# HGRN2 outputs: the three coarsest score products gathered in one PSUM bank and copied by ScalarE

### What does this kernel compute?

```python
cum = jnp.cumsum(lf, axis=2)                       # log decays
diff = cum[:, :, :, None] - cum[:, :, None, :]
decay = jnp.exp(jnp.where(tri[:, :, None, None], diff, -jnp.inf))
scores = jnp.einsum('bnthk,bntshk,bnshk->bnhts', qc, decay, kc)
o_intra = jnp.einsum('bnhts,bnshv->bnthv', scores, vc)
o_inter = einsum('bthk,bhkv->bthv', q * exp(cum), state)   # per chunk, state carried
o = o_intra + o_inter
```

### Which lines change?

For each block the product of level -1 is written to a bank as before. Levels 0 and 1 now multiply only the quadrants that belong to them, two and four per head, straight over the diagonal's product in the same bank. One ScalarE copy takes the bank to HA, where three masked placements of VectorE stood. VectorE's clearing of HA goes, and the copies of the outputs go from VectorE to ScalarE. ScalarE does both copies behind the exponential of level 2.

```diff
+    single = len(LEVELS) - 2
+    bank_use = lambda b, l: (single + 1) * b + max(0, l - 1)
+    score_bank = lambda b, l: K.PS[:, bank_use(b, l) % 3, :]
...
             def place(n):
                 b, l = rounds[n]
+                if l < 2:
+                    return
                 v.wait_ge(scored.sem, scored.at(n + 1))
-                if n:
+                if l == 2:
+                    v.wait_ge(coarse_copied.sem, coarse_copied.at(b + 1))
+                else:
                     v.wait_ge(placed.sem, placed.last())
...
-            def output(b):
-                v.wait_ge(summed.sem, summed.at(b + 1))
-                v.tensor_copy(K.OUTB[:, b, :], K.PS[:, 6 + b % 2, :]).then_inc(taken.sem, taken.up())
-
-            v.memset(K.HA[:, :, :], 0.0).then_inc(own.sem, own.up())
-            v.wait_ge(own.sem, own.last())
...
-                if l == 0 and b:
-                    output(b - 1)
...
         @block.scalar
         def _(act):
+            def copy_coarse(b):
+                act.wait_ge(scored.sem, scored.at(8 * b + 3))
+                if b >= 2:
+                    act.wait_ge(summed.sem, summed.at(b - 1))
+                act.activation(K.HA[:, b % 2, :], score_bank(b, 1), ACT.Copy
+                               ).then_inc(coarse_copied.sem, coarse_copied.up())
+
+            def output(b):
+                act.wait_ge(summed.sem, summed.at(b + 1))
+                act.activation(K.OUTB[:, b, :], K.PS[:, 6 + b % 2, :], ACT.Copy).then_inc(taken.sem, taken.up())
...
+                if l == 2:
+                    copy_coarse(b)
+                    if b:
+                        output(b - 1)
                 for u in ended(n - 2):
                     M.copy(act, u)
...
+            output(3)
...
         @block.tensor
...
-                    ins = pe.matmul(K.PS[:, n % 3, h * P:h * P + P], K.HK[:, s, h * P:h * P + P], right,
-                                    start=True, stop=True)
+                    if l < 0 or l >= 2:
+                        right = K.HR[:, s, h * P:h * P + P] if l >= 0 else Q[:, h, b * P:b * P + P]
+                        ins = pe.matmul(bank[:, h * P:h * P + P], K.HK[:, s, h * P:h * P + P], right,
+                                        start=True, stop=True, skip_group_check=True)
+                        continue
+                    w = LEVELS[l]
+                    for g in range(P // w):
+                        keys, queries = g * w, (g ^ 1) * w
+                        ins = pe.matmul(bank[keys:keys + w, h * P + queries:h * P + queries + w],
+                                        K.HK[:, s, h * P + keys:h * P + keys + w],
+                                        K.HR[:, s, h * P + queries:h * P + queries + w],
+                                        start=True, stop=True, skip_group_check=True)
```

More of the change, by code:

```diff
@@ L1130, in hgrn2 @@
     R = len(rounds)
+    coarse_copied = K.counted("coarse_scores_copied")
+    single = len(LEVELS) - 2
+    bank_use = lambda b, l: (single + 1) * b + max(0, l - 1)
+    score_bank = lambda b, l: K.PS[:, bank_use(b, l) % 3, :]
     M = Modulation(K, sections[6:], (3, 4, 5))
@@ L1150, in place @@
                 b, l = rounds[n]
+                if l < 2:
+                    return
                 v.wait_ge(scored.sem, scored.at(n + 1))
-                if n:
+                if l == 2:
+                    v.wait_ge(coarse_copied.sem, coarse_copied.at(b + 1))
+                else:
                     v.wait_ge(placed.sem, placed.last())
                 mask = K.MASKS[:, 1 + l, :].rearrange("p (o t) -> p o t", o=1)
-                ins = v.copy_predicated(h4(K.HA[:, b % 2, :]), mask.to_broadcast([P, 4, P]), h4(K.PS[:, n % 3, :]))
+                ins = v.copy_predicated(h4(K.HA[:, b % 2, :]), mask.to_broadcast([P, 4, P]), h4(score_bank(b, l)))
                 ins.then_inc(placed.sem, placed.up())
-            def output(b):
-                v.wait_ge(summed.sem, summed.at(b + 1))
-                v.tensor_copy(K.OUTB[:, b, :], K.PS[:, 6 + b % 2, :]).then_inc(taken.sem, taken.up())
-            v.memset(K.HA[:, :, :], 0.0).then_inc(own.sem, own.up())
-            v.wait_ge(own.sem, own.last())
             settle_modulation(K, v, 0, "ada_b0", ("mix0", "ffn0"), (2, 6))
@@ L1224, in _ @@
                     M.place(v, u)
-            output(3)
         @block.scalar
         def _(act):
+            def copy_coarse(b):
[7 more added lines that the diff above has]
+                act.activation(K.OUTB[:, b, :], K.PS[:, 6 + b % 2, :], ACT.Copy).then_inc(taken.sem, taken.up())
             for n, (b, l) in enumerate(rounds):
@@ L1251, in outputs @@
             def outputs(pe, b):
-                pe.wait_ge(placed.sem, placed.at(8 * (b + 1)))
+                pe.wait_ge(placed.sem, placed.at(single * (b + 1)))
                 if b >= 2:
@@ L1270, in _ @@
                 pe.wait_ge(qk.sem, qk.at(n + 1))
-                if n >= 3:
-                    pe.wait_ge(placed.sem, placed.at(n - 2))
-                for h in range(4):
-                    right = K.HR[:, s, h * P:h * P + P] if l >= 0 else Q[:, h, b * P:b * P + P]
-                    ins = pe.matmul(K.PS[:, n % 3, h * P:h * P + P], K.HK[:, s, h * P:h * P + P], right,
-                                    start=True, stop=True)
+                use = bank_use(b, l)
+                if use >= 3 and l not in (0, 1):
+                    last, which = divmod(use - 3, single + 1)
+                    if which:
+                        pe.wait_ge(placed.sem, placed.at(single * last + which))
+                    else:
+                        pe.wait_ge(coarse_copied.sem, coarse_copied.at(last + 1))
+                bank = score_bank(b, l)
+                for h in range(4):
+                    if l < 0 or l >= 2:
[10 more added lines that the diff above has]
+                                        start=True, stop=True, skip_group_check=True)
                 ins.then_inc(scored.sem, scored.up())
```

### Where does the old version spend its time?

The page is one execution under the profiler, slowest core; times in us unless marked ns, Lnnn a source line. Parts: engine busy times, 40 slices in busy tenths (PEclk is TensorE's granted clock), DMA queues, the critical chain, the costliest instruction groups (busy, mean ns, idle before and its releaser), DMA issues. The chain is left out here.

```text
span 2500.0 us, 31443 instructions
## 1 busy us (share of the span) xinstructions
PE 2015.4 (81%) x12959; PEld 1108.3 (44%) x12959; DVE 658.9 (26%) x1787; ACT 434.7 (17%) x813; POOL 81.8 (3%) x87
## 2 busy tenths in 40 slices
PE   6978977778799999999499967777777576768874
PEld 4843654557433333333185652222222254645552
DVE  1271037852201010101335530000000246341112
ACT  2141014531110001000214320000000044111110
POOL 0000000000000000000100000000000000011111
PEclk9988989989699999999798979999999887879998
DMA  7401269952499999999720029999999812149996
GB/s 283 104 18 51 68 235 363 353 177 93 155 385 364 407 380 398 393 388 397 276 85 18 19 101 422 421 421 420 420 419 421 332 55 89 68 182 407 409 409 242
DMA packets 178345, 665.41 MB, mean 266 GB/s; under 512 B 19948, under 2 KB 63761, under 8 KB 141332
## 3 DMA queue, kind: packets, MB, share of 16 engines
q1 hardware_dynamic: 163128, 625.49, 64.4%
q0 software_dynamic: 10944, 23.09, 2.5%
q10 hardware_dynamic: 4124, 14.72, 1.5%
HBM read 653.78 MB, written 26.23 MB: 272 GB/s over the span
## 5 line engine op out<-in xcount | busy, mean ns | idle before, releaser
L2291 PE MATMUL PS<-ring,AREA 128*64 128x512 f32 x1792 | 413.4, 603 | 128.1 <-DMA ring<-moe_w_down_in 40.3
L2031 PE MATMUL PS<-ring,AREA 128*32 128x512 f32 x4608 | 508.5, 596 | 0.8 <-DMA ring<-moe_w_up_in 0.8
L132 PE MATMUL PS<-ring,AREA 128*128 128x256 f32 (+2 forms) x1496 | 331.1, 384 | 8.8 <-PEq L88 8.0
L132 PEld LDWEIGHTS PS<-ring,AREA 128*128 128x128 f32 x1496 | 285.7, 192 | 53.0 <-issue 12.9
L2291 PEld LDWEIGHTS PS<-ring,AREA 128*64 128x64 f32 x1792 | 142.4, 138 | 362.5 <-issue 344.0
L2031 PEld LDWEIGHTS PS<-ring,AREA 128*32 128x32 f32 x4608 | 144.5, 110 | 327.3 <-issue 320.3
L132 PE MATMUL PS<-AREA 128*64 128x128 f32 (+5 forms) x616 | 130.8, 377 | 25.1 <-PEq L88 22.1
L2304 PE MATMUL PS<-ring,AREA 128*64 128x256 f32 x1024 | 119.8, 387 | 24.4 <-DMA ring<-w_gate_in 14.6
L132 PE MATMUL PS<-AREA,ring 128*128 128x512 f32 (+1 forms) x336 | 116.1, 507 | 1.8 <-PEq L88 1.1
L557 PE MATMUL PS<-IDENT,AREA 128*128 128x128 f32 x248 | 44.5, 359 | 87.4 <-PEq L88 87.4
L2304 PEld LDWEIGHTS PS<-ring,AREA 128*64 128x64 f32 x1024 | 84.0, 139 | 51.1 <-issue 18.5
(11 more groups left out here) (362 smaller groups left out, 1651.7 us busy)
## 6 DMA issues: line engine op xcount, KB each, us to landing
ring<-moe_w_gate_in SPq DMA_DIRECT2D x128, 1024.0 KB, 8.6
ring<-moe_w_up_in SPq DMA_DIRECT2D x128, 1024.0 KB, 10.0
ring<-moe_w_down_in SPq DMA_DIRECT2D x128, 1024.0 KB, 8.6
ring<-ada_w_in SPq DMA_DIRECT2D x48, 1024.0 KB, 10.2
ring<-w_gate_in SPq DMA_DIRECT2D x32, 1024.0 KB, 9.9
ring<-w_up_in SPq DMA_DIRECT2D x32, 1024.0 KB, 10.4
ring<-w_down_in SPq DMA_DIRECT2D x32, 1024.0 KB, 10.3
ring<-w_ada_in SPq DMA_DIRECT2D x24, 1024.0 KB, 8.7
```

The costliest lines, as they stand in the source:

```text
L132: ins = pe.matmul(out, left, right, start=first and i == 0, stop=last and i == len(pairs) - 1, skip_group_check=True)
L2031: ins = pe.matmul(K.PS[32 * j:32 * j + 32, bank, :], left[:, k, b * P + 32 * j:b * P + 32 * j + 32], w[i // 2][:, i % 2, half * 512:half * ...
L2291: ins = pe.matmul(K.PS[i * C:i * C + C, first_bank + half, :], left[:, (2 * c + k) * P + i * C:(2 * c + k) * P + i * C + C], pair[i][:, k, ...
```

### How long did it take before?

| | |
|---|---|
| median time, 3 runs | 2494.61 us (2490.98 to 2497.21) |
| the profiled execution's own time | 2501.82 us |
| its span in the trace | 2500.0 us |
| stretch that holds the HGRN2 outputs | about 408 to 524 us |
| 450 to 460 us: PE, DVE, ACT busy | 8.23, 9.71, 6.43 of 10 us |
| 440 to 450 us: PE, DVE, ACT busy | 6.63, 9.42, 5.64 of 10 us |
| DMA over 404 to 526 us | 348 GB/s on the mean, up to 418 GB/s |
| 530 to 540 us: DMA share | 0.25 |

### What did the forecast say?

VectorE was taken to set the phase's pace. Saving 2.6 us in each of three blocks, about 1 us in the first and 1 us for clearing HA makes 9.8 us; predicted 2485 us, range 2477 to 2491.

### Did it help?

Faster: a run takes 0.64% less time than it did.

The changed kernel takes 2479.57 us (median of 7 runs, 2476.48 to 2486.18), the kernel before 2495.60 us in the same comparison (7 runs, 2490.98 to 2502.18). The ratio is 0.9936 with a 95% interval of 0.9921 to 0.9951, so 16.0 us less, with 12.2 to 19.7 us as the interval.

What follows compares the result with a forecast made beforehand.

Steps and rivals of the forecast that it cites:

- this wait: VectorE stands still once a block, 3.48 us, until TensorE has finished the outputs, ahead of its output copy.
- the price of the quadrant products: TensorE, levels 0 and 1: full products' 1.26 us a round, plus 0.2 us for level 0 and 1.9 us for level 1.
- the wait would move to ScalarE: ScalarE's two copies and level 3's two activations follow TensorE, ending at 9.8 us; VectorE, ready at about 6.3 us, waits.
- the forecast 11.2 us: From the end of level 0's products to VectorE's end of level 3's products, against 13.8 us before.
- 2.6 us were forecast: Saving in each of three blocks, as level 3's products end at 11.2 instead of 13.8 us after level 0's.
- the 9.8 us that were forecast: Whole saving: 2.6 us in each of three blocks, about 1 us in the first, 1 us for clearing HA.
- strongest way to no gain: Quadrant products cost TensorE 2.5 us more per block than estimated, ScalarE's chain ends late, time stays at 2493 us.
- counted at 0.74 us: Each of the three placements a block taken from VectorE was counted at its duration, 0.74 us.
- the idle DMA behind the phase: DMA share of 0.25 behind the phase, taken to show that the weights don't hold the gain back.
- some 23 us: VectorE's relief: three placements a block, output copies with their waits in three blocks, and the clearing of HA.
- the terms ahead of the coarse copy: TensorE ends outputs at 4.2 us, then scores level 1, estimated 1.9 us, with 0.2 us more for level 0: 6.4 us.

### Why was the prediction right in direction and range, and too small in size?

**The main cause: VectorE no longer waits for the outputs.** Before, VectorE stood still 11.7 us in three blocks, 3.5 to 4.4 us each, ahead of its copies of the outputs. In the third and the fourth block of the kernel before:

```profile
470.41 0.69 DVE L1161 COPY AREA<-PS 128x512 f32<-128x512 f32 x1 [3.82 <-PE PS L132]
...
501.11 0.69 DVE L1161 COPY AREA<-PS 128x512 f32<-128x512 f32 x1 [4.39 <-PE PS L132]
```

With nothing changed but these copies moved to ScalarE, the phase (from ScalarE's first exponential to the next phase's first square) went from 124.2 to 110.3 us and the kernel from 2497.0 to 2480.5 us; the whole change has 109.4 us and 2479.6 us. With the rest of the change alone, the quadrants and ScalarE's copy of the gathered bank (the coarse copy), the phase was 119.4 us and the kernel took 2490.8 us. The prediction had named this wait, and forecast 2485 us, between 2477 and 2491 us.

**The step that failed: the price of the quadrant products.** The prediction said that the wait would move to ScalarE, whose coarse copy has to follow the outputs and level 1's products on TensorE, and that VectorE would wait about 3.5 us for it in each of three blocks. The chain is real: with level 1's products made five times over, they took 1.1 us more in the second block, and VectorE's wait there grew by 1.1 us. But its price was wrong. It was estimated from the full products, 1.26 us a round, with more for more instructions: about 1.5 us for level 0 and 1.9 us for level 1. The trace shows 0.69 and 0.46 us. Sixteen and 32 instructions on 64 and 32 output partitions, which stream as many columns in all, took less time than eight full ones, which took 1.13 us in stretches with a granted clock of 1.00. So the coarse copy began 4.3 us after level 0's products instead of 6.4 us, VectorE waited 0.9, 1.0 and 1.8 us, and the stretch from level 0 to level 3 took 9.2 us instead of the forecast 11.2 us (13.8 us before). That is 4.6 us saved in the second block, where 2.6 us were forecast; with 4.9 and 4.6 us in the other two, 14.1 us instead of 7.8 us. This is most of the difference between the 9.8 us that were forecast and the 17.05 us by which the work, up to the end of the last output copy, became shorter. The prediction's strongest way to no gain, that these products cost 2.5 us more a block than estimated, went the other way: they cost about 2.2 us less. The Trainium skill says in "TensorEngine Tiling (Array Packing)", section Key Properties, that different tiles can load weights and multiply in parallel; these short times agree with it.

**A smaller step: a placement is not worth its duration.** A masked placement lasts 0.73 us and was counted at 0.74 us. These are VectorE's first products of levels 1, 2, 3, 4 and 5 in the timeline of the changed kernel's first block; up to the start of level 3 VectorE places nothing between them, from there on once a round:

```profile
408.74 0.42 DVE L1198 TENSOR_TENSOR AREA<-AREA 128x256 f32<-128x256 f32 x1
...
411.48 0.42 DVE L1198 TENSOR_TENSOR AREA<-AREA 128x256 f32<-128x256 f32 x1
...
414.22 0.42 DVE L1198 TENSOR_TENSOR AREA<-AREA 128x256 f32<-128x256 f32 x1
...
417.38 0.42 DVE L1198 TENSOR_TENSOR AREA<-AREA 128x256 f32<-128x256 f32 x1
...
420.54 0.43 DVE L1198 TENSOR_TENSOR AREA<-AREA 128x256 f32<-128x256 f32 x1
```

A round takes 2.74 us without and 3.16 us with a placement: 0.42 us. Instructions of VectorE overlap at their ends, and without a placement the next differences start some 0.1 us after the last product ended, because they wait for it. By this estimate twelve placements are 5.0 us, and the clearing is 0.9 us; VectorE's new waits ahead of level 3 take 3.7 us of that. The 2.2 us left over are near the 2.7 us by which the work of the whole change is shorter than with the output copies alone moved (109.48 to 106.75 us).

**A step that missed: the weights do hold something back.** The prediction took the idle DMA behind the phase as a sign that they would not. In the shorter phase the transfers averaged 390 GB/s (349 GB/s over the phase before): 408 GB/s from 430 to 499 us, and 347 GB/s, with the DMA engines still busy throughout, while the last two loads were issued. That issue ended 0.5 us ahead of the next phase and held the boundary 2.6 us behind the last output copy. With these two loads issued in a later phase the gap was 0.4 us. This gave back 2.2 us of the 17.05 us by which the work became shorter.

**What was luck.** The two larger misses go opposite ways: the chain was cheaper than its price, and the weights took part of that back. Had the boundary not given back its 2.2 us, the time would have come, by this estimate, to about the range's lower end of 2477 us. Two sums of the prediction are a little off as well, without weight for its forecast: VectorE's "some 23 us" come to 22.3 us from the rows that it names, and the terms ahead of the coarse copy to 6.3 us, not 6.4 us.

### What carries over to other kernels?

When an in-order engine copies out a result that another engine has just begun, ask what it could do meanwhile; moving the copy to an engine that comes by later can bring nearly all of a larger change's gain. Price a moved wait by the whole chain up to the engine that waits for it, and look for a row of small tiled products before pricing these by full ones: the prediction was too small by that term. Where a phase gets shorter, look at what ran beside it at near its full rate, here the weight loads, for the next wait.

### What did the runs show that was not expected?

In the run that made level 1's products five times over, 160 short matmul instructions (32 output partitions, 32 columns) went through TensorE in 1.56 us, about 10 ns each. With four such bursts in the phase TensorE stood still once within or behind each, for 1.2 to 4.1 us in the middle of a group of matmuls, 10.8 us in all, and one of the two instruction queues moved 13 packets in the phase instead of the 9 of the changed kernel, of about 16 KB (0.21 MB by 13); the other moved 4 in both. That TensorE waited there for its instructions is inferred from this, and was not tried by itself. The Trainium skill says in "Runtime: NRT & Kernel Launch", section Instruction fetch mechanics, that instructions are refilled in blocks of 16 KiB, mostly hidden; the size of the packets agrees, and if that is what the standstills were, they were not hidden here.
